# Gating the expert rows as they leave PSUM on VectorE, with x1 as the first content of one array of sums

## The edit

The gate is loaded early, behind the mixer, and takes the place of the first tile of `x1` in SBUF, once `x1` has been stored as the first content of `ffn_d[1]`. The eviction of product 2 and of the shared expert's rows goes from ScalarE (copy) to VectorE (multiplied by the gate). The last stage adds the two arrays and normalises. TensorE waits for one more eviction in front of the last product 2 but one.

```diff
-        gate2 = at("gate2", RX + 16 * KIB, [P, D])
+        gate2 = at("gate2", RH, [P, D])
...
                 q.dma_start(h2_v[:, i], h2[:, i % 2]).then_inc(s_h2st[i % 2], 16)
+                q.dma_start(ffn_v[1][:, i], x1[:, i]).then_inc(s_xst, 16)
             q.wait_ge(s_zr, 1)
-            q.dma_start(ffn_d[0][SEQ:ROWS, :], zrow[:]).then_inc(s_zst, 16)
-            for i in range(NT + 1):
-                q.dma_start(ffn_d[1][i * P:(i + 1) * P, :], zrow[:]).then_inc(s_zst, 16)
+            for f in ffn_d:
+                q.dma_start(f[SEQ:ROWS, :], zrow[:]).then_inc(s_zst, 16)
+            q.wait_ge(s_xst, 16 * NT)
+            q.wait_ge(s_ssr, NT)
+            q.dma_start(gate2[:], modrow(5)).then_inc(s_bc, 16)
...
# ScalarE, the shared expert
-                    a.activation(shy[t % 2][:].rearrange("c (n f) -> c n f", n=2),
-                                 ps[:, 4 + 2 * (t % 2):6 + 2 * (t % 2), :], ACT.Copy).then_inc(s_sy, 1)
...
# ScalarE, a block of the loop
                     new_expert(act, i + 1, weights_high)
-                    if isinstance(i, int) and i == 1:
-                        continue
-                    reached(act, s_e2, i - 1)
-                    reached(act, s_sc[b], 16 * stored)
-                    rows_out(b)
...
# VectorE, the shared expert
+            def shared_rows(t):
...
+                tt(shy[t % 2][:].rearrange("c (n f) -> c n f", n=2), ps[:, 4 + 2 * (t % 2):6 + 2 * (t % 2), :],
+                   gate2[:].rearrange("c (n f) -> c n f", n=2), ALU.mult).then_inc(s_sy, 1)
...
+                if i >= 2:
+                    shared_rows(i - 2)
...
# VectorE, a block of the loop
+            def rows_out(b, bank=6):
+                tt(yo[b][:].rearrange("c (n f) -> c n f", n=2), ps[:, bank:bank + 2, :],
+                   gate2[:].rearrange("c (n f) -> c n f", n=2), ALU.mult).then_inc(s_ey, 1)
...
                     onehot(i + 3, 1 - b)
+                    if not (isinstance(i, int) and i == 1):
+                        reached(dve, s_e2, i - 1)
+                        reached(dve, s_sc[b], 16 * stored)
+                        rows_out(b)
                     new_expert(dve, i + 1, weights_low)
...
# VectorE, the last stage
-            for i in range(NT):
-                f = ffn1[:, i]
-                dve.wait_ge(s_x[i], 48)
-                step(tt(f, f, gate2[:], ALU.mult))
-                step.run(tt(x1[:, i], x1[:, i], f, ALU.add))
-            step.settle()
...
                     dve.wait_ge(s_even[min(i, 2 + i // 4)], 32)
-                    step(tt(f, f, gate2[:], ALU.mult))
-                    tt(x1[:, i], x1[:, i], f, ALU.add).then_inc(s_x2, 1)
+                    dve.wait_ge(s_x[i], 48)
+                    tt(f, f, ffn1[:, i], ALU.add).then_inc(s_x2, 1)
```

More of the change, by code:

```diff
@@ L371, in layer_kernel @@
         s_zst = sem("spare_rows_stored")
+        s_xst = sem("x1_stored")
         s_zr = sem("zero_rows")
@@ L406, in layer_kernel @@
         s_even = s_ada0
-        s_fbc = sem("final_rows_loaded")
         s_x2 = sem("x2_ready")
@@ L594, in _ @@
             q.wait_ge(s_syst[1], 16 * 4)
-            q.dma_start(gfin[:], bcast(g_final, P)).then_inc(s_fbc, 16)
-            q.dma_start(gate2[:], modrow(5)).then_inc(s_fbc, 16)
+            q.dma_start(gfin[:], bcast(g_final, P)).then_inc(s_bc, 16)
             def blocks_up_to(e):
@@ L812, in weights_high, with store_shared @@
                      .then_inc(s_whi, 1)
+            def store_shared(t):
+                act.wait_ge(s_sy, t + 1)
+                act.dma_start(ffn_v[0][:, t], shy[t % 2][:]).then_inc(s_syst[t % 2], 16)
             for i in range(NT + 1):
@@ L822, in _ @@
                     a.activation(sil[i % 2][:], ps[:, i % 2, 0:FE], ACT.Silu).then_inc(s_sl, 1)
[L823 to L827, removed]
-                    a.activation(shy[t % 2][:].rearrange("c (n f) -> c n f", n=2),
-                                 ps[:, 4 + 2 * (t % 2):6 + 2 * (t % 2), :], ACT.Copy).then_inc(s_sy, 1)
-                    act.wait_ge(s_sy, t + 1)
-                    act.dma_start(ffn_v[0][:, t], shy[t % 2][:]).then_inc(s_syst[t % 2], 16)
+                if i >= 2:
+                    store_shared(i - 2)
+            store_shared(NT - 1)
             n_blocks = act.value_load(nblk[0:1, 0:1], min_val=NE, max_val=MAX_BLOCKS)
-            n_less_2 = act.value_load(nblk[0:1, 1:2], min_val=NE - 2, max_val=MAX_BLOCKS - 2)
             def turned_high(i, b):
@@ L842, in turned_high @@
                                  ps[:, 4 + kq, :].rearrange("p (k c) -> p k c", k=4), ACT.Copy).then_inc(s_xgA, 1)
-            def rows_out(b, bank=6):
-                a.activation(yo[b][:].rearrange("c (n f) -> c n f", n=2), ps[:, bank:bank + 2, :], ACT.Copy)\
-                 .then_inc(s_ey, 1)
             def silu(b):
@@ L858, in pair @@
             def pair(j):
-                for i, b, stored in ((2 * j + 1, 1, j - 1), (2 * j + 2, 0, j)):
+                for i, b in ((2 * j + 1, 1), (2 * j + 2, 0)):
                     if not (isinstance(i, int) and i == 1):
@@ L882, in _ @@
             hidden_turned(0)
[L883 to L888, removed]
             a.activation(rs[:, 0, 0:1], eps[:], ACT.Sqrt).then_inc(s_rms, 1)
@@ L894, in _ @@
                     act.wait_ge(s_ssf, i)
-                a.activation(shy[0][:], x1[:, i], ACT.Square, accum_out=ss[:, 4, i:i + 1]).then_inc(s_ssf, 1)
+                a.activation(shy[0][:], ffn[:, i], ACT.Square, accum_out=ss[:, 4, i:i + 1]).then_inc(s_ssf, 1)
                 act.wait_ge(s_ssf, i + 1)
@@ L1270, in _ @@
             last = (n_blocks // 2) * 2
+            n_less_2 = pe.value_load(nblk[0:1, 1:2], min_val=NE - 2, max_val=MAX_BLOCKS - 2)
             e, e_last = expert(last - 1), expert(last)
@@ L1274, in _ @@
             pe.wait_ge(s_ehe, last)
+            pe.wait_ge(s_ey, (n_less_2 // 2) * 2 + 1)
             product2(e, 1)
@@ L1676, in second_slots @@
                 slots(1, 1)
+            def shared_rows(t):
+                dve.wait_ge(s_m2, t + 1)
+                if t == 0:
+                    dve.wait_ge(s_bc, 80)
+                if t >= 2:
+                    dve.wait_ge(s_syst[t % 2], 16 * (t // 2))
+                tt(shy[t % 2][:].rearrange("c (n f) -> c n f", n=2), ps[:, 4 + 2 * (t % 2):6 + 2 * (t % 2), :],
+                   gate2[:].rearrange("c (n f) -> c n f", n=2), ALU.mult).then_inc(s_sy, 1)
             portions = {0: [r_groups], 1: [r_group_choice, r_top], 2: [r_select, r_selected],
@@ L1717, in _ @@
             weights_low(0)
+            shared_rows(NT - 1)
             turned_low(0, 0)
@@ L1753, in _ @@
             pick_rows(last - 1, 1)
+            dve.wait_ge(s_e2, last)
+            rows_out(1)
             dve.wait_ge(s_sc[0], 16 * (n_blocks // 2))
             pick_rows(last, 0)
-            dve.wait_ge(s_fbc, 32)
-            for i in range(NT):
-                f = ffn1[:, i]
-                dve.wait_ge(s_x[i], 48)
-                step(tt(f, f, gate2[:], ALU.mult))
-                step.run(tt(x1[:, i], x1[:, i], f, ALU.add))
-            step.settle()
+            dve.wait_ge(s_e2, last + 1)
+            rows_out(0, bank=4)
+            dve.wait_ge(s_bc, 96)
             for i in range(NT + 1):
@@ L1772, in _ @@
                     step(v.reciprocal(rs[:, 4, one(i - 1)], rs[:, 4, one(i - 1)]))
-                    v.scalar_tensor_tensor(res[:, i - 1], x1[:, i - 1], rs[:, 4, one(i - 1)], gfin[:],
+                    v.scalar_tensor_tensor(res[:, i - 1], ffn[:, i - 1], rs[:, 4, one(i - 1)], gfin[:],
                                            ALU.mult, ALU.mult).then_inc(s_res, 1)
@@ L1886, in _ @@
             gp.wait_ge(s_h2st[1], 16 * 4)
-            gp.wait_ge(s_zst, 16 * (NT + 2))
+            gp.wait_ge(s_zst, 16 * 2)
+            gp.wait_ge(s_xst, 16 * NT)
             gp.wait_ge(s_tab, 1)
```

## The computation

```python
x = x + gate1[:, None, :] * y                     # x1 in the kernel
h2 = modulate(rms_norm(x, g_ffn), shift2, scale2).reshape(bsz * seq, d)
ffn = swiglu(h2, ws1, ws3, ws2) + routed_experts(h2, w_router, router_bias, w1, w3, w2)
x = x + gate2[:, None, :] * ffn.reshape(bsz, seq, d)
return rms_norm(x, g_final)
```

## Where the time went without the edit

| | |
|---|---|
| median of 3 runs | 1588.2 us (1586.25 to 1589.53) |
| the profiled execution | 1589.55 us, span 1587.8 us |
| busy share of the span | TensorE 93%, VectorE 60%, ScalarE 37%, GpSimd 27% |
| TensorE busy, 700 to 1400 us | 100.00 us of every 100, granted clock 1.00 |
| VectorE busy, 700 to 1400 us | 64.68 to 78.34 us of every 100 |
| DMA engines' share, 700 to 1400 us | 0.79 to 1.00 |
| ScalarE copies product 2 to `yo` (L845) | 83 times, mean 1010 ns; 1.03 us in the middle of the loop |
| ScalarE copies the shared expert's rows (L828) | 1.02 us each, 8 of them |
| VectorE's scaled eviction of the same shape in the stage before (L1529) | 1.28 us |
| the row split of a block ends (L1704), its product 1 starts (L1217), near 1004 us | 1003.19 us, 1004.39 us |
| product 2, eight matrix products (L1233) | 3.68 us |
| data moved, last two slices of 39.7 us | 204 and 153 GB/s |

### Its profile

One profiled execution on the slowest core, in us unless ns is written; L12 is line 12 of the kernel. 1 busy time (PEld: TensorE's weight loads), 2 busy tenths in 40 slices (PEclk: granted clock), 3 DMA queues, 4 the chain that ended last, 5 costly groups with the idle time before them and its releaser, 6 DMA issues.

```text
span 1587.8 us, 24910 instructions
## 1 busy us (share of the span) xinstructions
PE 1470.7 (93%) x5963; PEld 923.0 (58%) x5964; DVE 956.1 (60%) x1897; ACT 594.9 (37%) x887; POOL 424.1 (27%) x496
## 2 busy tenths in 40 slices
PE   5898999999999999899999999999999999999930
PEld 3465444445444444577777777777777777777610
DVE  5364466510243264777787787677667777688739
ACT  5101001021311211555565565455445555566512
POOL 0891000000000000133333333333333334334410
PEclk9898999999999999899999999999999999999965
DMA  8531333310430341789899899889878789899763
GB/s 305 162 91 65 120 120 118 135 40 0 161 124 40 134 184 63 282 289 359 266 340 362 273 371 323 259 279 307 291 238 301 248 307 339 270 360 365 250 204 153
DMA packets 115429, 353.11 MB, mean 222 GB/s; under 512 B 22905, under 2 KB 59706, under 8 KB 90178
## 3 DMA queue, kind: packets, MB, share of 16 engines
q1 hardware_dynamic: 89482, 279.30, 46.0%
q0 software_dynamic: 24192, 68.71, 19.2%
q10 hardware_dynamic: 1720, 4.67, 0.8%
HBM read 310.21 MB, written 61.36 MB: 234 GB/s over the span
## 4 chain that ended last, share of the span: by engine, by line
PE 86%; DVE 6%; DMA 3%; issue 2%; ACT 1%; SPq 1%; ACTq 0%; DVEq 0%; POOLq 0%; POOL 0%
PE ps L1233 18%; PE ps L1005 15%; PE ps L1219 9%; PE ps L1217 9%; PE ps L1218 9%; PE ps L1082 6%; PE ps L1205 5%; PE ps L1161 3%; PE ps L964 2%; PE ps L921 2%; PE ps L1182 1%; PE ps L1224 1%; PE ps L1142 1%; DMA w2t<-in_w 1%; PE ps L1132 1%
## 5 line engine op out<-in xcount | busy, mean ns | idle before, releaser
L1713 DVE TENSOR_TENSOR w_parts<-w_raw,w_parts (+1 forms) x256 | 296.5, 1220 | 47.0 <-ACT w_parts L810 39.0
L1233 PE MATMUL ps<-w2t,hidT 128*128 x664 | 307.9, 607 | 4.7 <-ACT hidT L852 4.7
L1217 PE MATMUL ps<-w_parts,xgh 128*128 (+1 forms) x664 | 294.6, 444 | 5.9 <-DVE xgl L1704 5.9
L810 ACT ACTIVATE w_parts<-w_raw (+1 forms) x256 | 249.7, 1046 | 57.0 <-issue 36.1
L1219 PE MATMUL ps<-w_parts,xgl 128*128 (+1 forms) x664 | 262.2, 395 | 0.0
L1218 PE MATMUL ps<-w_parts,xgh 128*128 (+1 forms) x664 | 259.9, 391 | 0.0
L1005 PE MATMUL ps<-hT,win 128*128 128x512 f32 x576 | 251.4, 593 | 1.5 <-ACT U L699 0.8
L1233 PEld LDWEIGHTS ps<-w2t,hidT 128*128 128x128 f32 x664 | 120.3, 191 | 125.9 <-issue 125.9
L1905 POOL TENSOR_TENSOR pwt<-pwt 128x1 f32<-128x1 f32 x165 | 58.7, 356 | 477.8 <-DVE slot_id L1656 335.3
L1005 PEld LDWEIGHTS ps<-hT,win 128*128 128x128 f32 x576 | 107.9, 190 | 132.2 <-issue 131.0
L1882 POOL DMA_INDIRECT ffn_d<-yo,row_id x83 | 176.1, 2122 | 20.7 <-issue 20.4
(11 more groups left out here) (323 smaller groups left out, 1501.1 us busy)
## 6 DMA issues: line engine op xcount, KB each, us to landing
w_raw<-in_w SPq DMA_DIRECT2D x128, 1024.0 KB, 10.1
w2t<-in_w SPq DMA_DIRECT2D x64, 1024.0 KB, 11.7
wada<-in_w_ada SPq DMA_DIRECT2D x16, 1024.0 KB, 5.4
win<-in_w_in SPq DMA_DIRECT2D x18, 512.0 KB, 6.4
ada<-in_w_ada SPq DMA_DIRECT2D x4, 2048.0 KB, 17.1
ffn_d<-zrow SPq DMA_DIRECT2D x10, 512.0 KB, 5.0
ffn<-ffn_d SPq DMA_DIRECT2D x10, 512.0 KB, 9.1
x_tok<-in_x SPq DMA_DIRECT2D x8, 512.0 KB, 6.5
```

Of the source, the lines that this page charges most:

```text
L810: a.activation(w_parts[:, bass.ds(high_of(e) + n * (W13 // 4), W13 // 4)], raw[:, bass.ds(low_of(e) - W_LO + n * (W13 // 4), W13 // 4)], A ...
L1217: t.matmul(ps[:, b, :], xgh[b][:, k, :], high[:, :, k, :], start=(k == 0), stop=False)
L1233: mm = t.matmul(ps[:, bank + n, :], hidT[b][:, k, :], w[:, bass.ds(third(e) * FK + k, 1), n * 512:(n + 1) * 512], start=(k == 0), stop=(k ...
L1713: tt(w_parts[:, bass.ds(low, W13 // 4)], raw[:, bass.ds(low - W_LO, W13 // 4)], w_parts[:, bass.ds(high_of(e) + n * (W13 // 4), W13 // 4)] ...
```

## On the chip

New time over old: 0.9905, so faster.

The changed kernel took 1572.28 us (1571.82 to 1572.68) beside 1587.22 us for the kernel before: ratio 0.9905, 95% interval 0.9888 to 0.9922. It is 0.95% faster, where 1609 us had been forecast.

What follows compares the result with a forecast made beforehand. TensorE was taken to bound the loop, VectorE nearly as long; 38 us loop loss - 18 us last stage + 1 us shared rows = +21 us, giving 1609 us, range 1594 to 1623.

Steps and rivals of the forecast that it cites:

- What bounds the loop: Expert loop: TensorE sets the pace at 10.34 us a block; VectorE nearly as long, 10.10 us in new-expert blocks.
- Without any idle time: Expert loop, new-expert blocks: VectorE runs 10.10 us without rest, so about 1.2 us of eviction makes about 11.3 us.
- The count of blocks that pay: Expert loop: about 43 of some 63 new-expert blocks pass 0.8 to 1 us each to TensorE, say 38 us.
- The last stage: After the loop: sums begin about 1541, 2.7 us a tile instead of 3.79, end about 1569; returns 18 us.
- The shared rows: Ahead of the loop: moved onto VectorE beside the routing, they cost about 1 us.
- The rival: Expert loop: VectorE's sequencer gaps or TensorE's slack absorb the delay, only the tail counts; near 1572 us; faster given 0.12.

## Review

### Why the prediction was wrong

**The main cause of the measured outcome** is the shorter last stage. From the end of the last product 2 to the end of the span it took 62.52 us before and 44.44 us after, 18.08 us less, while all that comes ahead of it grew by 0.98 us. With ScalarE copying the rows in the loop as before (and the gate left out there), and the rest of the change in place, the kernel took 1571.58 us (1566.79 to 1572.64) beside 1572.28 us for the whole change: within that spread, the move of the eviction onto VectorE neither helped nor cost.

**What bounds the loop: right.** TensorE sets the pace at 10.34 us a block, and VectorE is close behind. With a second, useless operation of the eviction's length on VectorE the kernel took 1619.92 us.

**"Without any idle time": the step that failed.** The prediction took VectorE's 10.10 us in a block with a new expert as work from end to end, added 1.2 us, and came to 11.3 us, 1 us beyond TensorE's period. But the row it quoted for the low parts carries a bracket, 0.60 us idle, and such idle time stands ahead of the low parts of 62 blocks, 45.2 us in all. VectorE's sequencer was busy there with two register loads (the experts of this block and the next), register operations, a comparison and a branch, while VectorE itself had nothing queued to do. The eviction went ahead of the loads and covered that place: the idle time fell to 2.6 us. That is 42.6 us of about 70 us that the eviction adds in those blocks; shorter pauses of VectorE took in most of the rest, and the 62 blocks together grew by 8.0 us. The block measured grew from 10.10 to 10.40 us, 0.06 us above TensorE's 10.34; over the 43 blocks that follow another block with a new expert, the median went from 10.34 to 10.44 us. Such a drift fits into the 1.2 us between the end of the row split and product 1: TensorE waited for the row split once, 2.1 us, before and after alike. The loop grew by 0.65 us instead of 38.

That the loads made the stretch is in the trace, where the two of them and their register operations take from 1067.1 to 1068.4 us of a stretch that ends at 1068.96; ScalarE's high parts were late in one of the 62 blocks only, the last, by 4.6 us. It was also shown by moving things. With the eviction put behind the low parts, where it covers no loads, the stretch was back at 0.61 us, the block took 11.27 us and the kernel 1647.24 us. With the eviction left there and only the three register loads of a block put at its start, the stretch vanished and the kernel took 1577.07 us.

The Trainium skill, in "Advanced Engine Details and Errata", section "Sequencer Loop", describes the mechanism: the sequencer pushes instructions for the engine into a queue, executes control instructions itself, and "Other engine instructions can be read & queued while ucode executes". The trace agrees: with 1.28 us of work queued ahead of the loads 0.60 us stood idle, and with 1.28 and 1.22 us queued, none. The same page of the Trainium skill, section "Control Flow Timing", gives a compare-and-branch about 108 ns. The trace has 43 ns for this one, and the measurement decides. The branch alone does not fill the 0.60 us, and with the loads moved away it stood in the same place and the stretch was gone.

**The count of blocks that pay: borne out in one run, for a cost that did not arise.** The prediction let some 43 blocks pass 0.8 to 1 us each to TensorE. With a second operation of the eviction's length added ahead of the low parts, whose length no idle stretch covered, TensorE waited for the row split in 41 blocks, at most 1.0 us each, and the kernel lost 48 us against the changed one. With the eviction behind the low parts, at nearly the block length forecast, 55 blocks waited, for the PSUM bank, and the kernel lost 75 us.

**The last stage: right in size, in part by luck.** Forecast: 18 us, sums from 1541 on, 2.7 us a tile, the end held by the last four tiles, landing at 1554. Measured: 18.08 us, sums from 1546.59 on after 19.06 us of waiting for loads, 2.53 us a tile, and VectorE never waiting for a load again. The sums started 5.6 us later than forecast. Against that stood a pause for the last tiles that did not come (2.2 us by the forecast's own figures), 0.17 us less for each of eight tiles, and about 1 us by which all ahead of the stage was later. So the errors in the parts largely cancelled.

**The shared rows: right that they cost little.** Moved onto VectorE beside the routing they were to cost 1 us; the loop began 0.33 us later, which is less than one trace of each kernel can tell from nothing.

**The rival.** The strongest way to the other side that the prediction named, sequencer gaps that absorb the eviction or lateness within TensorE's slack, with 1572 us, is what happened: pauses took most, and the slack hid the 8.0 us that were left. It was given too little weight: the chance of a faster kernel stood at 0.12.

### What to carry to other kernels

An engine that seems to run straight through can still have room: read every bracket in its row before calling it full, and ask what its queue does there. In this kernel the idle time behind register loads took in an operation placed right ahead of them, about 0.7 us of its 1.13 us; with a second operation there the kernel lost 48 us. Behind the low parts, with the loads uncovered, the same eviction cost 75 us, and with the loads moved to the start of the block, under the low parts of the block before, 5 us. Where such an engine is close to the limit, try the place of its register loads as well as that of its work.

### What the runs showed of the hardware that was not expected

Two register loads, a comparison and a branch on VectorE's queue, with their register operations, take longer than an operation of 1024 columns: from the start of the one-hot rows to the start of the low parts passed 1068.96 - 1067.08 = 1.88 us, 1.28 of them covered. In the records of VectorE's sequencer one load took 0.30 us and register operations behind it 0.19 us, the compare-and-branch 0.04 us. One load ahead of the one-hot rows showed as about 0.66 us of idle time in each block, before and after the change alike, and vanished in the run with the loads at the start of the block.

The label of a wait can mislead: 37.2 us of the kernel before, in 49 blocks, were put down to ScalarE's high parts. In all but one of these blocks (4.6 us) the first high part was ready before VectorE's preceding operation ended, and the time went with VectorE's own loads.

A shift of one operation by one place, behind the low parts instead of ahead of them, cost 75 us of 1572. TensorE waited 58.7 us in 55 blocks for the PSUM bank that the operation freed later. With the register loads out of the way the same place cost 5 us.
